# Neighbourhood attention in tiles of grid columns, and three head-normalisation passes on GpSimd

**Profile.** One profiled execution on the slowest core, in us unless ns is written; L12 is line 12 of the kernel. 1 busy time (PEld: TensorE's weight loads), 2 busy tenths in 40 slices (PEclk: granted clock), 3 DMA queues, 4 the chain that ended last, 5 costly groups with the idle time before them and its releaser, 6 DMA issues. The chain is left out here.

```text
span 3650.8 us, 38302 instructions
## 1 busy us (share of the span) xinstructions
PE 3449.6 (94%) x14904; PEld 2498.0 (68%) x14904; DVE 1962.3 (54%) x3428; ACT 702.4 (19%) x1448; POOL 959.6 (26%) x768
## 2 busy tenths in 40 slices
PE   5999968999999999977999999999999999899999
PEld 4568835555555556864888884688886644688887
DVE  5840486767664631066854465755435345665542
ACT  2101353101010110144111114211101112311110
POOL 0101412223233100131344420334441010134443
PEclk9999689999999999969999999999999999999999
DMA  5431400233331111230222221222222221022222
GB/s 230 154 99 52 127 24 23 93 115 115 116 115 58 64 48 61 64 94 11 70 93 81 87 98 58 78 72 83 90 86 98 80 73 51 2 81 81 93 81 93
DMA packets 56915, 300.51 MB, mean 82 GB/s; under 512 B 6720, under 2 KB 6848, under 8 KB 30624
## 3 DMA queue, kind: packets, MB, share of 16 engines
q1 hardware_dynamic: 45216, 260.84, 21.3%
q0 software_dynamic: 6528, 18.75, 1.6%
q10 hardware_dynamic: 4992, 18.48, 1.4%
HBM read 293.19 MB, written 2.88 MB: 81 GB/s over the span
## 5 line engine op out<-in xcount | busy, mean ns | idle before, releaser
L633 PE MATMUL psum<-big,scratch 128*128 128x256 f32 (+1 forms) x2240 | 605.6, 426 | 0.0
L2342 POOL TENSOR_TENSOR scratch<-ring 128x512 f32<-128x512 f32 (+1 forms) x148 | 187.3, 1265 | 1564.6 <-PE psum L633 1201.5
L608 PE MATMUL psum<-H,ring 128*128 128x512 f32 x1184 | 551.3, 599 | 13.4 <-ACT H L1252 11.5
L633 PEld LDWEIGHTS psum<-big,scratch 128*128 128x128 f32 x2240 | 425.6, 190 | 163.7
L633 PE MATMUL psum<-H,scratch 128*128 128x256 f32 (+1 forms) x1856 | 435.7, 389 | 4.3 <-ACT cb L1181 2.7
L633 PE MATMUL psum<-big,ring 128*128 128x256 f32 (+1 forms) x1520 | 403.9, 418 | 13.7 <-DVE big L1838 4.9
L633 PEld LDWEIGHTS psum<-H,scratch 128*128 128x128 f32 x1856 | 350.6, 190 | 74.4 <-ACT cb L1181 8.4
L633 PE MATMUL psum<-H,ring 128*128 128x256 f32 (+1 forms) x1408 | 375.2, 411 | 9.5 <-ACT H L1252 4.2
L608 PEld LDWEIGHTS psum<-H,ring 128*128 128x128 f32 x1184 | 226.1, 192 | 218.6 <-issue 205.0
L633 PEld LDWEIGHTS psum<-big,ring 128*128 128x128 f32 x1520 | 287.7, 190 | 115.9 <-DVE big L1838 6.5
L633 PEld LDWEIGHTS psum<-H,ring 128*128 128x128 f32 x1408 | 271.6, 194 | 85.3 <-issue 9.1
(11 more groups left out here) (350 smaller groups left out, 4370.4 us busy)
## 6 DMA issues: line engine op xcount, KB each, us to landing
ring<-in_wall SPq DMA_DIRECT2D x202, 1024.0 KB, 4.9
big<-in_wada SPq DMA_DIRECT2D x48, 512.0 KB, 3.6
big<-in_wada POOLq DMA_DIRECT2D x32, 512.0 KB, 4.8
big<-in_wada ACTq DMA_DIRECT2D x4, 2048.0 KB, 19.5
scratch<-in_rpb ACTq DMA_DIRECT2D x16, 448.0 KB, 3.7
H<-negd SPq DMA_DIRECT2D x5, 768.0 KB, 9.2
X<-in_xin SPq DMA_DIRECT2D x4, 768.0 KB, 11.8
H<-negd SPq DMA_DIRECT2D x5, 512.0 KB, 8.5
```

The source lines that it names most:

```text
L608: mm = pe.matmul(bank(b), lhsT, rhs_x(k0 + k), start=first, stop=last)
L633: mm = pe.matmul(fast_bank(st, q, b), lhsT, rhs(k), start=start and k == 0, stop=k == kt - 1, skip_group_check=True)
L2342: pool.tensor_tensor(s1, a21, a22, ALU.add).then_inc(combo_own, 1)
```

**Timings so far.**

| what | value |
| --- | --- |
| time, median of 3 (lowest to highest) | 3655.55 us (3653.4 to 3662.41) |
| profiled execution's own time; its span | 3652.93 us; 3650.8 us |
| busy share of the span: PE, DVE, ACT, POOL | 94%, 54%, 19%, 26% |
| attention of the first layer: first scores, first transpose after it | 455.40 us, 590.75 us |
| attention of the second layer: the same | 1607.45 us, 1721.40 us |
| GpSimd's mask addition, 128x896, in the first layer | 2098 ns |

**Task.**

```python
# head normalisation of the recurrent mixer, then its output gate
def head_layernorm(h, g):
    mu = jnp.mean(h, axis=-1, keepdims=True)
    var = jnp.mean(jnp.square(h - mu), axis=-1, keepdims=True)
    return merge_heads((h - mu) * lax.rsqrt(var + EPS)) * g
y = head_layernorm(hx_f + hx_b, norm_g) * jax.nn.sigmoid(o)

# neighbourhood attention: a query at column c sees 16 columns, all 8 rows, and the whole context
col_start = jnp.clip(cols - 16 // 2, 0, 64 - 16)
col_mask = (cols[None, :] >= col_start[:, None]) & (cols[None, :] < col_start[:, None] + 16)
def row_block(r):                       # rs is 0 for 8 rows: every key row is seen
    s_loc = einsum('bhqd,bhrkd->bhqrk', q_r, k_r) + bias
    s_loc = where(col_mask[:, None, :], s_loc, -inf)
    s_ctx = einsum('bhqd,bhcd->bhqc', q_r, kch)
    p = softmax(concatenate([s_loc, s_ctx], -1))
    return p_loc @ v_r + p_ctx @ vch    # per head
```

**Modification.** Queries, keys and values of the image are kept by grid column instead of by grid row, so a tile of 128 queries is 16 columns by 8 rows, and only 256 image keys (32 columns by 8 rows) are scored for it. Of the four tiles one (`q == 1`) is made of two halves of 64 queries with different key windows. Score banks hold two units and the probabilities have three buffers. For this the values are projected with channels on the partitions, written by column and transposed (`value_turn`, `value_copy`). The bias table has 1024 columns for each head instead of 896. The gate projection of the recurrent mixer now comes after the value projection. In the head normalisation the subtraction of the mean, the product with the inverse root and the product with the gate go to GpSimd, between its mask additions. Cut to its core:

```diff
+        NA_PARTS = [[(0, 0, P, 0)], [(0, 128, 64, 0), (64, 320, 64, 256)], [(0, 192, P, 128)], [(0, 384, P, 256)]]
+        NA_VALUES = [(0, 0, 0, 192), (1, 1, 0, 192), (0, 1, 192, 128), (1, 2, 192, 128), (0, 2, 320, 192), (1, 3, 320, 192)]
 # TensorE, projections
+            def value_turn(l, f):
+                u = LAYER_UNITS * l + 20 + f
+                pe.wait_ge(acc_free[u % 2], u // 2 + 1)
+                if f:
+                    pe.wait_ge(kv_copied, 7 * l + 3 + f)
+                for t in range(TT):
+                    at = (6 + t // 4) * 512 + t % 4 * P
+                    mm = pe.transpose(psum[:, at:at + P], VF[:, f, t * P:(t + 1) * P], ident)
+                mm.then_inc(kv_turned, 1)
-                        elif j < 5:
-                            key_turn(l, j - 2)
-                        elif 6 <= j < 10:
-                            state_parts(l, j - 6)
+                        elif j == 2:
+                            key_turn(l, 0)
+                            key_turn(l, 1)
+                        elif j == 3:
+                            key_turn(l, 2)
+                        elif j < 8:
+                            state_parts(l, j - 4)
+                        if 5 <= j < 9:
+                            value_turn(l, j - 5)
 # TensorE, attention
-                    if u:
-                        pe.wait_ge(nMax, 2 * (u0 + u))
+                    if u >= 2:
+                        pe.wait_ge(nMax, 2 * (u0 + u - 1))
...
+                        for to, q0, n, k0 in NA_PARTS[q]:
+                            for keys in (CTX + k0, 0):
+                                for i in range(2):
+                                    hp, c0 = slice(64 * i, 64 * i + 64), at + 512 * i + (0 if keys else 256)
+                                    mm = pe.matmul(psum[to:to + n, c0:c0 + 256], QN[hp, p, CTX + q0:CTX + q0 + n],
+                                                   KN[hp, p, keys:keys + 256], start=True, stop=True)
-                            for c in range(TT):
+                            for c in range(4):
...
+                        parts = [(c, CT + t, q0, n, None) for c, t, q0, n in NA_VALUES]
+                        parts = [(2 + c, c, 0, SEQ, None) for c in range(CT)] + parts
...
                 scores(0)
+                scores(1)
                 for u in range(len(units)):
-                    if u + 1 < len(units):
-                        scores(u + 1)
-                    turn(u)
+                    if u + 2 < len(units):
+                        scores(u + 2)
                     if u and units[u - 1][1] in ends:
                         values(u - 1)
+                    turn(u)
 # VectorE, attention
-                            step(dve.tensor_tensor_reduce(x[:, i, 0:512], bank(2 * i), bias_b[(2 * p + i) % 4][:, b:b + 512], -1.0,
+                            step(dve.tensor_tensor_reduce(x[:, i, 0:256], psum[:, s0:s0 + 256],
+                                                          bias_b[(2 * p + i) % 4][:, q * 256:(q + 1) * 256], -1.0,
                                                           1e30, ALU.add, ALU.min, first))
...
                 for u in range(len(units)):
-                    normalise(u)
                     if u + 1 < len(units):
                         scores(u + 1)
+                    normalise(u)
 # VectorE, head normalisation
-                    dve.tensor_tensor(hs, hs, spread(mean), ALU.subtract).then_inc(ln_cent, 1)
...
-                    step(dve.tensor_tensor(hs, hs, spread(std), ALU.mult))
-                    dve.tensor_tensor(HS[:, :, t0:, :], HS[:, :, t0:, :], o, ALU.mult).then_inc(hs_ready, 1)
+                return {1: means, 5: variance, 8: inverse_root}
 # GpSimd
+                mean, _, std, hs, _, spread = layer_norm(l)
+                for h in range(4):
+                    add_mask(h)
+                pool.wait_ge(ln_stat, 3 * l + 1)
+                pool.tensor_tensor(hs, hs, spread(mean), ALU.subtract).then_inc(ln_cent, 1)
+                for h in range(4, 6):
+                    add_mask(h)
+                pool.wait_ge(ln_stat, 3 * l + 3)
+                pool.wait_ge(ln_cent, l + 1)
+                pool.tensor_tensor(hs, hs, spread(std), ALU.mult).then_inc(combo_own, 1)
+                for h in range(6, NH):
+                    add_mask(h)
...
+                pool.tensor_tensor(HS[:, :, t0:, :], HS[:, :, t0:, :], OM[:, t0:, :].rearrange("p t (x c) -> p x t c", x=4),
+                                   ALU.mult).then_inc(hs_ready, 1)
```

More of the change, by code:

```diff
@@ L200, in build @@
         sin_t = con_s[:, 768:1280]
[L201 to L204, removed]
+        colmask = con_s[:, 1280:1408]
+        sign2 = con_s[0:ROPE2, 1408:1409]
+        tri = [con_s[:, 1441 + d * P:1441 + (d + 1) * P] for d in range(2)]
+        invf = con_s[0:ROPE2, 1440:1441]
         def bank(b, n=512, parts=P):
@@ L229, in build @@
         KT = region(21552, TT, 512)
-        PTX = region(0, 2, TT, SEQ)
-        PTC = S_[:, 3584:4608].rearrange("p (i c t) -> p i c t", i=2, c=CT)
-        SX = [region(12288 + b * 1536, 2, TOK) for b in range(2)]
+        VF = region(15408, 4, TOK)
+        PTX = region(0, 8, SEQ)
+        PTC = wx[:, 0:1024].rearrange("p (i c t) -> p i c t", i=2, c=CT)
+        SX = [region(12288 + b * 1024, 2, 512) for b in range(3)]
         H6 = H_[:].rearrange("p (k t c) -> p k t c", k=DT, c=P)
@@ L265, in build @@
         wg = S_[:, 3840:4864]
-        bias_b = [S_[:, b * 896:(b + 1) * 896] for b in range(4)]
+        bias_b = [S_[:, b * 1024:(b + 1) * 1024] for b in range(4)]
         Ssb = [S_[:, 1792 + b * 768:1792 + (b + 1) * 768] for b in range(2)]
@@ L484, in near, with by_column, by_row, turned_tile @@
             return max(a - 1, 0)
+        def by_column(ap):
+            return ap.rearrange("p (c r) -> p r c", r=ROWS)
+        def by_row(ap):
+            return ap.rearrange("p (r c) -> p r c", r=ROWS)
         def na_units(l):
-            return [(p, q) for p in range(NH // 2) for q in (["c"] if l == 0 else []) + list(range(CT, TT))]
+            return [(p, q) for p in range(NH // 2) for q in (["c"] if l == 0 else []) + list(range(4))]
+        NA_PARTS = [[(0, 0, P, 0)], [(0, 128, 64, 0), (64, 320, 64, 256)], [(0, 192, P, 128)], [(0, 384, P, 256)]]
+        NA_VALUES = [(0, 0, 0, 192), (1, 1, 0, 192), (0, 1, 192, 128), (1, 2, 192, 128), (0, 2, 320, 192), (1, 3, 320, 192)]
+        def turned_tile(q):
+            if q == 1:
+                return PTX[:, :, 128:512].rearrange("p x (h t) -> p x h t", t=192)[:, :, :, 0:64]
+            at = NA_PARTS[q][0][1]
+            return PTX[:, :, at:at + P]
+        def layer_norm(l):
+            t0 = 0 if l == 0 else CT
+            n8 = (TT - t0) * NH
+            mean, var, std = (small[:, c:c + n8].rearrange("p (x n) -> p x n", x=4) for c in (48, 96, 144))
+            hs = HS.rearrange("p x t (i d) -> p x (t i) d", i=2)[:, :, 2 * t0:, :]
+            sq = SQ.rearrange("p x t (i d) -> p x (t i) d", i=2)[:, :, 2 * t0:, :]
+            return mean, var, std, hs, sq, lambda cols: cols.unsqueeze(3).to_broadcast([P, 4, 2 * (TT - t0), HD])
         NA0 = [0, len(na_units(0)), len(na_units(0)) + len(na_units(1))]
@@ L806, in state_parts @@
                 if p == 0:
[L807 to L809 removed]
+                    pe.wait_ge(kv_copied, 7 * l + 3)
+                else:
+                    pe.wait_ge(states_ready, 4 * l + p)
                 for t in range(TT):
[L811 removed]
+                    at = (4 + t // 3) * 512 + (t % 3) * 130
                     for i in range(2):
@@ L934, in scores @@
                     p, q = units[u]
-                    if u:
-                        pe.wait_ge(nMax, 2 * (u0 + u))
[L937 to L947, removed]
+                    if u >= 2:
+                        pe.wait_ge(nMax, 2 * (u0 + u - 1))
+                    at = 1024 * (u % 2)
+                    if q == "c":
+                        for t in range(CT):
+                            for i in range(2):
+                                hp = slice(64 * i, 64 * i + 64)
+                                mm = pe.matmul(psum[:, at + 512 * i + t * CTX:at + 512 * i + (t + 1) * CTX],
+                                               QN[hp, p, t * P:(t + 1) * P], KN[hp, p, 0:CTX], start=True, stop=True)
+                    else:
+                        for to, q0, n, k0 in NA_PARTS[q]:
+                            for keys in (CTX + k0, 0):
+                                for i in range(2):
+                                    hp, c0 = slice(64 * i, 64 * i + 64), at + 512 * i + (0 if keys else 256)
+                                    mm = pe.matmul(psum[to:to + n, c0:c0 + 256], QN[hp, p, CTX + q0:CTX + q0 + n],
+                                                   KN[hp, p, keys:keys + 256], start=True, stop=True)
                     mm.then_inc(nS, 1)
@@ L973, in values @@
                         pe.wait_ge(nY, done)
[L974 to L976 removed]
+                    if q == "c":
```

(111 more changed lines are left out.)

73 lines of the change are left out of this document (40 added, 33 removed).

**Effect.** The kernel now needs 1.7% less time.

| | before | after |
| --- | --- | --- |
| median (lowest to highest) | 3655.55 us (3653.4 to 3662.41); with a fourth run, 3657.8 us | 3594.2 us (3593.14 to 3600.06) |
| ratio | | 0.9829, 95% interval 0.9812 to 0.9847 |
| profiled execution's own time; its span | 3652.93; 3650.8 us | 3593.49; 3591.7 us |

What follows compares the result with a forecast made beforehand. The prediction took VectorE to bound the two neighbourhood-attention stages, 135 and 114 us of the span. Its terms, -30 - 19 - 12 + 8 + 6 = -47 us, gave 3608 us, between 3580 and 3642 us.

Steps and rivals of the forecast that it cites:

- less VectorE work by smaller tiles (-30): Both attention stages: first score pass 512 to 256 columns, normalisation 768 to 512, 2 x 32 x 0.47 = 30 us less.
- three normalisation passes moved off VectorE (-19): Attention stages: the three head-normalisation passes leave VectorE, 19 us over both layers; attention hides GpSimd's slower passes.
- scores issued earlier (-12): Attention stages: scores issued two units ahead, before the value products, return perhaps 12 us of VectorE's waits.
- 24 value transposes per layer (+8): Projections, which TensorE fills: 24 added value transposes per layer cost about 8 us in all.
- VectorE's passes stretching beside GpSimd (+6): Attention stages: VectorE's passes stretch while GpSimd's moved passes run, taken as 6 us.
- VectorE bounds the stages: Both attention stages, 135 and 114 us: VectorE is the bound; its rows sum to about 80 us in the later.
- most of its idle time is its wait for the next unit's scores: Later attention stage: most time beyond VectorE's 80 us is waiting for scores behind TensorE's 5.4 us block of value products.
- a lower granted clock of TensorE eats the gain: Attention stages: TensorE's work per unit exceeds VectorE's at a lower clock; about 3665 us; slower by over 0.3%: chance 0.06.

**Why the sum came near while its terms missed.**

The forecast was 3608 us, made of five terms: less VectorE work by smaller tiles (-30), three normalisation passes moved off VectorE (-19), scores issued earlier (-12), 24 value transposes per layer (+8), and VectorE's passes stretching beside GpSimd (+6). Measured was 3594.2 us, 61 us less than before. **The main cause is the attention stages, 66.5 us shorter, in two nearly equal parts: the smaller tiles alone took 33.5 us off the time, and the new order of work on TensorE and VectorE another 30 us. The moved passes gave nothing.**

- *VectorE bounds the stages, and most of its idle time is its wait for the next unit's scores.* In the changed kernel VectorE bounds them: with the three head-normalisation passes left out altogether it was 17 us faster than with them on VectorE, all that they occupied there. For the kernel before no run shows it; there VectorE was busy for 174 of 249 us and TensorE for 177. The second half was read too large: in the second layer the wait for scores was 17.2 of 38.5 us idle, and 6.4 us were a wait for ScalarE's exponentials.
- *Smaller tiles, -30, and value transposes, +8.* Right in direction, near in size. With the smaller tiles alone VectorE's busy time fell from 174.1 to 151.2 us, 22.9 us less where 30 were forecast. The first score pass gave its 17 us (686 to 419 ns, 64 times). The normalisation gave less: undisturbed it went from 620 to 486 ns, but the forecast started from a mean of 676 ns, which held the time that GpSimd's mask additions added, and with the smaller tiles alone the mean in the second layer was still 664. Unforecast were 14 us of idle time that the smaller tiles also took away; 10 of them were VectorE's wait for image scores, 31.1 us over both layers before and 21.1 with the tiles alone. TensorE's busy time fell as well, from 176.5 to 147.6 us, and no run parts what each engine's saving gave. The projections grew by 5.0 us in the whole change against 8.
- *Scores issued earlier, the new order, -12.* This term was too small: with the old order put back the kernel took 3624.5 us against 3594.2. The forecast saw one wait, that for scores behind the value products. There were two. With the passes on VectorE, the smaller tiles alone took 3622.5 us, TensorE's new order with VectorE's old one 3608.6 and both new 3592.9, so TensorE's order gives about 14 us (12 by the ratios to the kernel before, as the runs were on two chips) and VectorE's about 16. VectorE's makes the score passes of the next unit ahead of the division of this one, while ScalarE still exponentiates. Without it VectorE waited 7.9 us for exponentials in the second layer, with it 1.3. TensorE's order is two edits, scores two units ahead and value products before the transposes, and no run parted them. Part of this may be the clock: TensorE's busy time in the stages fell from 147.6 us with the tiles alone to 130.4 us with the order (passes on VectorE both times), at a granted clock of 0.74 and 0.78 against 0.84 and 0.88. No run separated that. And with the passes on GpSimd, 13 of the order's 30 us are not waits: the order moves the normalisations off the start of the GpSimd passes, which hold them (next point), and VectorE's busy time falls from 160.9 to 147.5 us (the image normalisations alone from 64.9 to 49.0).
- *The three head-normalisation passes moved to GpSimd, -19, and VectorE's passes stretched beside them, +6.* This step failed: it should have given 13 us and gave none, 3592.9 us with the passes on VectorE, 3594.2 us with them on GpSimd. Off VectorE came 17.0 us (the 19 held 1.8 us by which a GpSimd mask addition had lengthened one pass, 4.04 us instead of 2.29); back came 17.0 us of longer normalisations. The error was to price the sharing at 6 us, as a stretch. It is a hold: a 128x512 normalisation of 0.49 us that begins inside a GpSimd pass ends about 0.3 us after that pass ends, whatever is left of it; one took 3.27 us. The score passes, which read PSUM, are not held: 362 to 426 ns in all 64. The hold costs so much here because VectorE makes two normalisations in each unit, which takes 2.9 us where nothing waits, and all six GpSimd passes, of 3.6 to 6.7 us, met one. When each GpSimd pass was cut in four, the mean normalisation fell from 766 to 648 ns and VectorE's busy time by 9 us; the time fell by 3.9 us by the medians, which the intervals do not settle.
- *The rival: a lower granted clock of TensorE eats the gain (3665 us).* It did not happen. With the smaller tiles alone the clock did fall, to 0.74 and 0.78 from 0.87 and 0.86, and 33.5 us were gained nonetheless; in the whole change it is 0.84 and 0.86.

The misses had opposite signs: about 14 us too much for the passes, 18 us too little for the order and 11 us too little for tiles and transposes together (33.5 measured, 22 forecast). That leaves the 15 us by which the sum missed: that it came so near is in good part luck.

The Trainium skill, page "SBUF — State Buffer", section "SBUF: two separate sides", says that the port pair which VectorE and GpSimd share is locked for a whole instruction and the loser blocks until it is free, and that of VectorE's work only the faster SBUF modes and operations with two SBUF inputs are concerned. The trace agrees: the normalisation takes 3.27 us beside a GpSimd pass and 0.486 without one, the product of two SBUF operands 4.04 instead of 2.29, and neither the passes from PSUM nor the reduction from SBUF (685 to 687 ns) change.

**What to carry to other kernels.**

Before elementwise work is moved from VectorE to GpSimd, look in the trace for VectorE passes within SBUF that last longer beside a GpSimd instruction: here the multiplications by a scalar were held to the end of the instruction that they met, and moving 17.0 us of work gained nothing. A move should pay more beside passes that are not held, such as those from PSUM, or beside idle time, which no run here tried. Shorter GpSimd instructions took 9 us off VectorE's busy time, but a gain in time is not settled. When an engine that may bound a stage is idle for 30% of it, list its waits by releaser and give each its own reordering: here TensorE's new order, against the wait for scores, and VectorE's, against that for exponentials, were worth about 14 and 16 us, together nearly as much as the smaller tiles. A mean duration read from a shared trace (676 ns) may hold another engine's interference; take the median of the undisturbed ones as the base.

**What the runs showed of the hardware.**

- A VectorE multiplication by a scalar from SBUF to SBUF that begins during a GpSimd pass is held to its end: 3.27 us instead of 0.49, ending 0.28 us after the GpSimd pass; with 128x256 one took 6.76 us instead of 0.35. A VectorE score pass that reads PSUM took its usual 0.42 us beside the same GpSimd instruction, and a reduction and a reciprocal within SBUF their usual 0.69 and 0.15 us beside another.
- A 128x512 multiplication by a scalar takes 486 ns on VectorE from SBUF and 677 ns on average from PSUM. The Trainium skill, page "VectorE: DVE Perf Modes", section "The perf-mode tier table (the rule you actually need)", gives fp32 from SBUF a faster mode for such passes, and its part "Why PSUM operands drop a tier" takes that mode away for fp32 operands in PSUM; the two durations agree with it.
- GpSimd's 128x2048 pass takes 3.62 us when one operand is spread over 64 columns and 4.52 us with two full operands; VectorE takes 2.29 us for either.
